# Solve and recurrence four slots later, and the weights' remainders on GpSimd, in a hybrid delta-rule and sparse-attention block

## The chip, the cores and the metric

The program runs on the eight cores of one Trainium2 chip. Core c computes the block's output for its own 128 tokens; each core holds the sequence up to those tokens, and all weights. A core has TensorE (PE, with its weight loads as PEld), VectorE (DVE), ScalarE (ACT), GpSimd (POOL) and SyncE (SP), which here issues the DMAs; each executes its own list of instructions in order, and they meet at semaphores. The metric is the device time in microseconds of the slowest core.

## What is computed

A block of width 1024 over 1024 tokens: a modulated RMS norm, one wide projection, and two branches that are gated and merged. The sparse-attention branch is done before the stage of this change. The other branch is the gated delta rule, for 8 heads of width 128. Cut to what matters:

```python
qkv = causal_dwconv_silu(concatenate([qa, ka, va]), conv_w)     # 4 taps, then SiLU
qa, ka = l2norm(qa) * 128 ** -0.5, l2norm(ka)
a_mat = where(strict, einsum('id,jd->ij', kb, k) * gamma, 0)    # kb = k * beta, per chunk
sol = triangular_solve(a_mat + eye, rhs, lower=True)            # unit lower triangle
def step(S, xs):                                                # over the chunks, in order
    v_new = u_n - w_n @ S
    o = qg_n @ S + attn_n @ v_new
    S = S * exp(dl_n) + kd_n.T @ v_new
ya = (rms_norm(o) * silu(za)) @ w_o_gdn
out = (sigmoid(ga) * ya + sigmoid(gb) * yb) @ w_out ; x = rms_norm(x + gate * out)
```

The kernel takes chunks of 128 tokens, so a head has 8 tiles, 8 systems of 128x128 and 8 steps of the state.

## The kernel before, in words

`phase_delta` does this branch. Its order is written out by hand in slots: each engine's block loops `for slot in range(END)`, asks for each head h what is due at `u = slot - 24 * h`, and emits it. Slots are no times; they only set each engine's own order, and the semaphores do the rest. Below, block n means slots 24n to 24n+23. PE takes slots in pairs: first the projection of both slots, then the fill matmuls, the recurrence, and then what the heads have due.

**Projection (PE).** In block n head n is projected, K in slots 0 to 7 of the block, V in 8 to 15, Q (only the last 132 tokens) in 20 to 23. Slots 16 to 19 hold no projection. Weights are split in two: `w_hi` is the weight rounded to fp16 (`cast`, ACT, L1269), `w_lo` the remainder weight minus `w_hi` in bf16 (`rest`, L1090); a product is three matmuls (`three`, L113 to L115). Pieces are numbered m = 3n (K), 3n+1 (V), 3n+2 (Q). The fp32 weights arrive by SP's `load(m)` into two buffers (it waits for the remainder of m-2), the halves have three buffers. Before, DVE takes the remainders of V and Q, POOL those of K.

**After the projection.** ACT evicts to `raw` and scales the last tap; DVE adds three taps (`convolve`, L1340): for K in slots 8, 9, 10, for V in 17, 19, 22. In slot 12 PE forms the products of K with itself (L1569), DVE takes their diagonals (`lengths`) and scales (`scales`, L1369 to L1374) and in slots 14 and 15 writes the eight systems (`system`, L1385). SP writes the diagonal 16x16 blocks to DRAM and loads them back spread out (`diagonal`, slot 15); POOL inverts them by 15 rounds of two small operations (`substitute`, slot 16, L1156 and L1158), after two operations of 1024 columns (`spans`, L1166 and L1170) for the next head's decays. `base_ok` says that POOL is done. For the last head DVE does the inversion itself (`last_base`, slots 192 to 199).

**The solve** of head h lies in block h+1. DVE expands the inverses (`expand`, L1412 to L1419, waits for `base_ok`), then come three doublings, in each of which PE does a `middle` product and an `outer` product, with a small DVE or ACT step after each: middle16 (L1609), `x16` on DVE (L1505), outer16 (L1618), subtraction and transposes on DVE (L1492, L1439), middle32 (L1625), copies on ACT (L1288), outer32 (L1632), subtraction and transposes (L1480, L1439), middle64 (L1638), a copy on ACT (L1284), outer64 (L1644) and a subtraction (L1473). PE has these at u = 34, 36, 38, 40, 42, 44, slots 10 to 20 of block h+1. Around them V is transposed (`turn_v`, L1580, u = 42) and K (`turn_k`, L1586, u = 44), and DVE scales them (`values`, `keys`, L1401 and L1362).

**The recurrence** of head h then runs for 24 steps of two slots each (`step_of`, from u = 44, odd heads 46), three steps for each tile: one PE product, then DVE (`residual`, L1445), one PE product (L1659), then ACT (`normal`, L1253), one PE product (L1678), then DVE (`advance`, L1454). Two heads run side by side.

**Fill.** In blocks 0 to 3 PE also computes a gate chunk in slots 14 to 21, into PSUM bank 0; ACT takes it out in slot 22 (L1321, with a table load), and the next block's K projection waits for that (`filled`), as it writes the same bank.

**The tail.** From slot 192 no projection is left; the last two heads' recurrence, the last solve, the last gate and the first part of the merge's product (slots from MEET) run there, then `phase_merge`.

Of the kernel before, what the change touches and what calls it, by code (L numbers as in the profile page):

```python
# [975 lines left out]
def phase_delta(nc, g):  # L976
# [6 lines left out]
    with ExitStack() as ctx:  # L983
# [53 lines left out]

        def step_of(h, u):

            e = u - FIRST - 2 * (h % 2)  # L1040
            return e // 2 if e >= 0 and e % 2 == 0 and e // 2 < 3 * NT else None
# [25 lines left out]
        NORM = SLOTS * (EARLY - 1) + FIRST + 2 + 6 * NT + 4  # L1067
# [15 lines left out]
        by_pool = lambda m: m >= 2 and m % 3 == 0  # L1083

        def rest(ops, engine, m):

            engine.wait_ge(w_cast, m + 1)
            if m:
                engine.wait_ge(w_ready, m)
            ops.tensor_tensor(w_lo[:, m % 3], w32[:, m % 2], w_hi[:, m % 3], ALU.subtract).then_inc(w_ready, 1)  # L1090
# [4 lines left out]
        def _(sp):  # L1095
# [30 lines left out]
            for slot in range(END):  # L1126
                if slot % 8 == 6 and AHEAD <= slot // 8 + 3 < PIECES:
                    load(slot // 8 + 3)
# [14 lines left out]
        def _(pool):  # L1143
# [18 lines left out]

            def spans(h):
# [9 lines left out]
            for slot in range(END):  # L1173
                if slot % 8 == 5 and 3 <= slot // 8 + 2 < PIECES and by_pool(slot // 8 + 2):
                    rest(nc.gpsimd, pool, slot // 8 + 2)
# [16 lines left out]
                if slot % SLOTS == 16 and slot < SLOTS * H:  # L1192
                    if slot // SLOTS + 1 < H:
                        spans(slot // SLOTS + 1)
                        substitute(slot // SLOTS)

        @block.scalar
        def _(act):
# [72 lines left out]
            for slot in range(END):  # L1271
# [7 lines left out]
                for h in heads(slot):  # L1279
                    u = slot - SLOTS * h  # L1280
                    if u == 42:
# [3 lines left out]
                    if u == 38:  # L1285
# [14 lines left out]
                if slot % 8 == 4 and 3 <= slot // 8 + 2 < PIECES:  # L1300
                    cast(slot // 8 + 2)
# [22 lines left out]
        def _(dve):  # L1324
# [135 lines left out]
            for slot in range(END):  # L1460
# [7 lines left out]
                for h in heads(slot):  # L1468
                    u = slot - SLOTS * h
                    if u == 44:  # L1470
# [16 lines left out]
                    if u == 36:  # L1487
# [12 lines left out]
                    if u == 35:  # L1500
# [7 lines left out]
                    if u == (33 if h in (0, H - 1) else 31):  # L1508
# [10 lines left out]
                    if u in (44, 45):  # L1519
                        keys(h, u - 44)  # L1520
# [15 lines left out]
                if slot % 8 == 5 and 3 <= slot // 8 + 2 < PIECES and not by_pool(slot // 8 + 2):  # L1536
                    rest(nc.vector, dve, slot // 8 + 2)

        @block.tensor
        def _(pe):  # L1540
# [198 lines left out]
            for slot in range(0, END, 2):  # L1739
# [227 lines left out]
```

## Time and profile before

| | |
|---|---|
| median of 3 runs | 688.48 us (686.28 to 691.12) |
| profiled execution, its own time | 688.3 us |
| its span on the slowest core, core 5 | 686.5 us (cores: 674.9 to 686.5) |
| PE busy | 596.1 us, 87% |
| DVE busy | 412.0 us, 60% |
| ACT busy | 276.1 us, 40% |
| POOL busy | 177.1 us, 26% |
| DVE remainders (L1090) | 14, 17.2 us |
| POOL remainders (L1090) | 7, 14.9 us, 2128 ns each |

The delta stage of core 5 lies between about 250 and 652 us of the span. In the lists below, a row of the timeline gives the start, the length, the engine, the line, the operation and, in brackets, how long the engine had stood idle and what ended it. Busy shares are means over stages, so the reading goes by stretches: block 5, for example, starts at 466.39 us (its K projection), its products end at 493.79, and block 6 starts at 509.07.

### The profile page before, as it was taken

Reading aid. Unit: us, or ns where it says so; the run is one execution under the profiler, and the core shown is the slowest. Engines: PE = TensorE matmul, PEld = TensorE weight load, DVE = VectorE, ACT = ScalarE, POOL = GpSimd, SP = SyncE. Lnnn points to the kernel's source line nnn. Section 1 sums busy time; section 2 is a strip of 40 time slices with the busy share of each in tenths; the row PEclk is TensorE's granted clock in tenths of the full one; section 3 lists DMA queues with packets and bytes.
Section 4 is the critical chain, followed back from the end, with each engine's and each line's share of the span. In section 5 each row is a group of like instructions: output and inputs, shape, how many; then the busy total and the mean of one; then the engine's idle time right before and its main releaser. Section 6 shows DMA issues by size and latency. Waiting matters only on the chain. (4 is left out here: it accounts for less than half of the span.)

```text
span 686.5 us, 11437 instructions; the slowest of 8 cores (674.9 to 686.5 us)
## 1 busy us (share of the span) xinstructions
PE 596.1 (87%) x4438; PEld 372.8 (54%) x4438; DVE 412.0 (60%) x899; ACT 276.1 (40%) x460; POOL 177.1 (26%) x273
## 2 busy tenths in 40 slices
PE   0599789899999889979898998999989899787875
PEld 0356338754678535445465565576665666556432
DVE  2456689999444016466476466684884957865222
ACT  3445423493343006342543453555443563523110
POOL 0100100372220022534823434244245341001000
PEclk9969899999999999989998999999999999989989
DMA  8989335438300250533624316225122230260350
GB/s 231 292 288 295 140 122 193 180 125 301 128 32 2 82 199 32 136 118 95 211 63 102 148 64 134 114 65 125 30 82 79 66 95 1 68 243 1 123 214 31
DMA packets 29734, 86.72 MB, mean 126 GB/s; under 512 B 11656, under 2 KB 13168, under 8 KB 23408
## 3 DMA queue, kind: packets, MB, share of 16 engines
q1 hardware_dynamic: 29680, 85.99, 39.2%
q8 instruction: 35, 0.57, 0.4%
q14 instruction: 19, 0.16, 0.1%
HBM read 84.88 MB, written 1.09 MB: 125 GB/s over the span
## 5 line engine op out<-in xcount | busy, mean ns | idle before, releaser
L113 PE MATMUL ps<-g_h_hi,g_w_hi 128*128 128x512 f16 (+2 forms) x368 | 131.8, 365 | 12.3 <-ACT g_late L1321 7.4
L115 PE MATMUL ps<-g_h_hi,g_w_lo 128*128 128x512 f16 (+2 forms) x368 | 131.9, 365 | 0.0
L114 PE MATMUL ps<-g_h_lo,g_w_hi 128*128 128x512 f16 (+2 forms) x368 | 131.9, 365 | 0.0
L113 PEld LDWEIGHTS ps<-g_h_hi,g_w_hi 128*128 128x128 f16 (+1 forms) x368 | 37.5, 102 | 46.8 <-issue 11.4
L1253 ACT ACTIVATE c_n_sb<-ps,c_s_neg 128x128 f32<-128x128 f32 x56 | 20.6, 367 | 94.4 <-PE ps L1659 84.1
L115 PEld LDWEIGHTS ps<-g_h_hi,g_w_lo 128*128 128x128 bf16 (+1 forms) x368 | 37.3, 101 | 38.3 <-issue 4.8
L1156 POOL TENSOR_TENSOR c_base<-g_late,c_base 128x120 f32<-128x120 f32 (+14 forms) x105 | 38.4, 366 | 70.4 <-DMA g_late<-diagonal_blocks 61.4
L114 PEld LDWEIGHTS ps<-g_h_lo,g_w_hi 128*128 128x128 f16 (+1 forms) x368 | 37.4, 102 | 32.1 <-issue 5.3
L1158 POOL TENSOR_TENSOR c_base<-c_base 128x120 f32<-128x120 f32 (+14 forms) x105 | 39.6, 377 | 8.2
L1445 DVE SCALAR_TENSOR_TENSOR c_r_sb<-ps,g_decays,c_vs 128x128 f32<-128x128 f32 x56 | 19.4, 347 | 35.1 <-PE ps L1654 35.0
L1090 POOL TENSOR_TENSOR g_w_lo<-g_w,g_w_hi 128x1024 bf16<-128x1024 f32 x7 | 14.9, 2128 | 92.5 <-ACT g_w_hi L1269 92.5
L1340 DVE SCALAR_TENSOR_TENSOR c_ky<-c_raw,g_cols,c_ky 128x1024 f32<-128x1024 f32 x24 | 30.7, 1280 | 13.2 <-ACT c_ky L1225 12.2
L1090 DVE TENSOR_TENSOR g_w_lo<-g_w,g_w_hi 128x1024 bf16<-128x1024 f32 x14 | 17.2, 1226 | 28.1 <-ACT g_w_hi L1269 28.1
L1340 DVE SCALAR_TENSOR_TENSOR c_vy<-c_raw,g_cols,c_vy 128x1024 f32<-128x1024 f32 x24 | 32.9, 1369 | 0.3
L1454 DVE SCALAR_TENSOR_TENSOR c_state<-c_state,g_decays,ps 128x128 f32<-128x128 f32 x48 | 16.5, 343 | 25.6 <-PE ps L1678 25.3
L1659 PE MATMUL ps<-c_r_sb,c_t 128*128 128x128 f32 x112 | 23.9, 296 | 8.8 <-DVE c_r_sb L1445 8.8
L1221 ACT COPY c_raw<-ps 128x512 f32<-128x512 f32 x32 | 18.5, 577 | 30.7 <-PE ps L115 30.5
L1712 PE MATMUL ps<-g_ring,g_h_own 128*128 128x512 f32 x64 | 30.6, 605 | 0.0
L1166 POOL TENSOR_TENSOR g_late<-g_late,g_csum 128x1024 f32<-128x1024 f32 x8 | 15.3, 1911 | 59.0 <-DMA g_late<-cumulative_sums 59.0
L1654 PE MATMUL ps<-c_state,c_ky 128*128 128x128 f32 x112 | 22.8, 286 | 6.1 <-DVE c_state L1454 6.1
L121 PE MATMUL ps<-g_late,g_const 128*8 128x128 f32 x48 | 7.2, 320 | 23.9 <-DVE g_late L445 23.9
L156 PE MATMUL ps<-g_ring,g_h_own 128*128 128x512 f32 x64 | 27.8, 592 | 0.0
(306 smaller groups left out, 1315.4 us busy)
## 6 DMA issues: line engine op xcount, KB each, us to landing
g_ring<-in_w_own SPq DMA_DIRECT2D x38, 1024.0 KB, 7.6
g_w<-in_w_kv SPq DMA_DIRECT2D x24, 512.0 KB, 9.2
a_ada<-in_w_mod SPq DMA_DIRECT2D x8, 1024.0 KB, 8.8
g_late<-diagonal_blocks SPq DMA_DIRECT2D x32, 256.0 KB
a_xt<-in_xt_dram SPq DMA_DIRECT2D x8, 512.0 KB, 11.1
g_late<-cumulative_sums SPq DMA_DIRECT2D x8, 512.0 KB, 4.3
g_w<-in_w_latent SPq DMA_DIRECT2D x1, 1024.0 KB, 14.8
b_uk<-in_uk_dram SPq DMA_DIRECT2D x1, 1024.0 KB, 8.2
```

The source lines that it names most:

```text
L113: pe.matmul(out, a_hi, b_hi, start=first, stop=False)
L114: pe.matmul(out, a_hi, b_lo, start=False, stop=False)
L115: return pe.matmul(out, a_lo, b_hi, start=False, stop=last)
L156: last = nc.tensor.matmul(out, rows(half * HALF_K + k), g.ring[:, s % RING, k], start=(half == 0 and k == 0), stop=(half == 1 and k == HAL ...
L1090: ops.tensor_tensor(w_lo[:, m % 3], w32[:, m % 2], w_hi[:, m % 3], ALU.subtract).then_inc(w_ready, 1)
L1156: nc.gpsimd.tensor_tensor(part, table[:, j, :, j + 1:BASE], tc[:, :, j:j + 1].broadcast_to([P, NT, left]), ALU.mult).then_inc(sub, 1)
L1158: nc.gpsimd.tensor_tensor(tc[:, :, j + 1:BASE], tc[:, :, j + 1:BASE], part, ALU.subtract).then_inc(sub, 1)
L1253: nc.scalar.activation(n_sb[:, c], at(6 + c, 1), ACT.Copy, scale=(s_neg if i else s_pos)[:, i, h:h + 1]).then_inc(n_ok[c], 1)
L1340: nc.vector.scalar_tensor_tensor(out=y, in0=came, scalar=taps[:, tap:tap + 1], in1=y, op0=ALU.mult, op1=ALU.add).then_inc(conv, 1)
L1654: mm(at(6 + c, 0), ky[:, h % 4, tok], state[:, c], start=True, stop=True).then_inc(ks[c], 1)
L1659: last = mm(at(6 + c, 1), t2[:, h % 3, i], r_sb[:, c], start=True, stop=True)
L1712: last = mm(bank(FILL_BANK[n]), g.h_own[:, k], g.ring[:, s % RING, k % HALF_K], start=(k == 0), stop=(k == KD - 1))
```

## The change

The solve, `turn_v`, `turn_k`, `values`, `keys` and the recurrence of a head are put 4 slots later, those of the last head 2 slots (`later`); `v = u - later(h)` stands where `u` stood. NORM, TURN and MEET follow head 5 and move by 4 slots. `scores`, `turn_q`, the taps, the products and the systems stay. All remainders are POOL's, in slots 8 (Q of this block), 13 (K of the next) and in slot 16 (V of the next) between `spans` and `substitute`. The load of V's weights moves from slot 14 to slot 10, its cast from slot 20 to slot 16.

```diff
+        def later(h):
+            return 4 if h + 1 < H else 2
...
-            e = u - FIRST - 2 * (h % 2)
+            e = u - FIRST - later(h) - 2 * (h % 2)
...
-        NORM = SLOTS * (EARLY - 1) + FIRST + 2 + 6 * NT + 4
+        NORM = SLOTS * (EARLY - 1) + FIRST + later(EARLY - 1) + 2 + 6 * NT + 4
...
-                if slot % 8 == 6 and AHEAD <= slot // 8 + 3 < PIECES:
-                    load(slot // 8 + 3)
+                m = slot // SLOTS * 3 + {6: 3, 10: 4, 22: 5}.get(slot % SLOTS, PIECES)
+                if AHEAD <= m < PIECES:
+                    load(m)
...
+            def rest(m):
+                pool.wait_ge(w_cast, m + 1)
+                nc.gpsimd.tensor_tensor(w_lo[:, m % 3], w32[:, m % 2], w_hi[:, m % 3], ALU.subtract).then_inc(w_ready, 1)
...
-                if slot % 8 == 5 and 3 <= slot // 8 + 2 < PIECES and by_pool(slot // 8 + 2):
-                    rest(nc.gpsimd, pool, slot // 8 + 2)
+                m = slot // SLOTS * 3 + {8: 2, 13: 3}.get(slot % SLOTS, PIECES)
+                if 3 <= m < PIECES:
+                    rest(m)
...
                         spans(slot // SLOTS + 1)
+                        rest(slot // SLOTS * 3 + 4)
                         substitute(slot // SLOTS)
...
-                if slot % 8 == 4 and 3 <= slot // 8 + 2 < PIECES:
-                    cast(slot // 8 + 2)
+                m = slot // SLOTS * 3 + {4: 2, 12: 3, 16: 4}.get(slot % SLOTS, PIECES)
+                if 3 <= m < PIECES:
+                    cast(m)
...
-                    if u == (33 if h in (0, H - 1) else 31):
+                    if v == (33 if h in (0, H - 1) else 31):
                         expand(h)
...
-                if slot % 8 == 5 and 3 <= slot // 8 + 2 < PIECES and not by_pool(slot // 8 + 2):
-                    rest(nc.vector, dve, slot // 8 + 2)
...
-                    if u == 44:
+                    if v == 44:
                         outer64(h)
```

In the same way `u` becomes `v` for the other steps of the solve on PE, DVE and ACT, for `turn_v`, `turn_k`, `values` and `keys`.

## Rows read from the trace of the kernel before

**Rows 1.** Windows, core 5: stretch, width, busy of PE, PEld, DVE, ACT, POOL, PEclk, DMA.

```profile
451.78:466.39 14.61, 13.49 (x168) 11.12 (x166) 13.21 (x45) 5.28 (x12) 7.66 (x4) 0.88 0.29 77
...
466.39:493.79 27.40, 26.39 (x198) 16.08 (x196) 16.38 (x32) 13.49 (x25) 10.25 (x30) 1.00 0.31 78
493.79:509.07 15.28, 12.55 (x168) 9.80 (x166) 14.63 (x44) 6.57 (x13) 7.61 (x4) 1.00 0.29 74
509.07:536.60 27.53, 26.30 (x198) 16.14 (x196) 16.41 (x33) 13.67 (x25) 10.47 (x30) 1.00 0.27 78
536.60:552.51 15.91, 13.49 (x168) 11.13 (x166) 14.55 (x45) 6.72 (x13) 6.62 (x4) 0.89 0.26 72
552.51:579.98 27.47, 26.30 (x198) 16.15 (x196) 16.38 (x32) 13.60 (x25) 10.23 (x30) 1.00 0.22 58
579.98:593.50 13.52, 12.27 (x168) 9.70 (x165) 12.62 (x44) 4.62 (x11) 0.00 (x0) 1.00 0.06 7
```

**Rows 2.** Waits of PE, 253 to 596 us: total, times, longest.

```profile
PE ps L113 <- ACT g_late L1321: 7.4, 3, 2.5
```

**Rows 3.** Waits of DVE, 253 to 596 us.

```profile
DVE g_late L1412 <- POOLq L1161: 8.5, 4, 3.2
```

**Rows 4.** Timeline of PE in block 5.

```profile
485.42 0.49 PE L1659 MATMUL ps<-c_r_sb,c_t 128*128 128x128 f32 x2 [0.68 <-DVE c_r_sb L1445]
...
498.65 0.49 PE L1659 MATMUL ps<-c_r_sb,c_t 128*128 128x128 f32 x2 [1.21 <-DVE c_r_sb L1445]
...
505.72 1.15 PE L1586 MATMUL ps<-g_const,c_ky 128*128 128x128 f32 x7
506.80 1.14 PE L1644 MATMUL ps<-c_t,c_corner 64*64 64x64 f32 x16
```

**Rows 5.** Timeline of DVE in block 5.

```profile
489.78 0.85 DVE L1505 TENSOR_TENSOR c_x<-ps,g_const 64x256 f32<-64x256 f32 x2
...
491.85 0.85 DVE L1492 TENSOR_TENSOR c_t<-c_t,ps 64x256 f32<-64x256 f32 x2 [0.84 <-PE ps L1618]
492.74 0.88 DVE L1439 STREAM_TRANSPOSE c_flip<-c_t 32x256 f32<-32x256 f32 x2
...
495.69 2.12 DVE L1369 TENSOR_SCALAR c_sse<-c_ssk 128x8 f32<-128x8 f32 x1
...
498.76 2.15 DVE L1385 SCALAR_TENSOR_TENSOR c_a_t<-ps,c_s_pos,c_gam 128x128 f32<-128x128 f32 x8
...
503.34 1.41 DVE L1340 SCALAR_TENSOR_TENSOR c_vy<-c_raw,g_cols,c_vy 128x1024 f32<-128x1024 f32 x1
```

**Rows 6.** Timeline of POOL in block 5.

```profile
495.65 2.12 POOL L1090 TENSOR_TENSOR g_w_lo<-g_w,g_w_hi 128x1024 bf16<-128x1024 f32 x1 [12.75 <-ACT g_w_hi L1269]
...
501.32 2.35 POOL L1170 TENSOR_TENSOR g_late<-g_late,g_const 128x1024 f32<-128x1024 f32 x1
...
512.78 0.52 POOL L1156 TENSOR_TENSOR c_base<-g_late,c_base 128x120 f32<-128x120 f32 x1 [7.88 <-DMA g_late<-diagonal_blocks]
```

**Rows 7.** Line L1340, V's taps: shortest, median, longest in ns, first and last start.

```profile
L1340 DVE SCALAR_TENSOR_TENSOR c_vy<-c_raw,g_cols,c_vy x24: 1268/1276/3185, 273.4 to 594.4; 128x1024 f32<-128x1024 f32 x24
```

**Rows 8.** Timeline of ACT, at the end of block 1 and in block 5.

```profile
325.87 1.28 ACT L1321 ACT_TABLE_LOAD   x1
327.16 0.60 ACT L1321 ACTIVATE g_late<-ps 128x512 f32<-128x512 f32 x1
...
504.54 0.58 ACT L1284 COPY c_corner<-ps 64x512 f32<-64x512 f32 x1 [2.41 <-PE ps L1638]
```

**Rows 9.** Timeline of DVE at the start of the tail.

```profile
593.04 1.14 DVE L1362 TENSOR_TENSOR c_kd<-ps,g_decays 128x512 f32<-128x512 f32 x2
...
597.83 0.28 DVE L1434 TENSOR_TENSOR c_base<-g_late,c_base 128x120 f32<-128x120 f32 x1 [1.34 <-DMA g_late<-diagonal_blocks]
```

**Rows 10.** Timeline of PE in the tail, two heads side by side.

```profile
626.26 0.49 PE L1654 MATMUL ps<-c_state,c_ky 128*128 128x128 f32 x2 [0.51 <-DVE c_state L1454]
...
627.19 0.49 PE L1659 MATMUL ps<-c_r_sb,c_t 128*128 128x128 f32 x2 [0.22 <-DVE c_r_sb L1445]
```

More of the change, by code:

```diff
@@ L1081, in filled @@
             engine.wait_ge(fill_ok, n + 1)
[L1083 to L1090, printed above, removed]
         block = ctx.enter_context(nc.Block())
@@ L1280, in _ @@
                     u = slot - SLOTS * h
-                    if u == 42:
+                    v = u - later(h)
+                    if v == 42:
                         act.wait_ge(xm, 3 * h + 3)
@@ L1284, in _ @@
                         nc.scalar.copy(x64, short(2)[64:128]).then_inc(x_ok, 1)
-                    if u == 38:
+                    if v == 38:
                         act.wait_ge(xm, 3 * h + 2)
@@ L1469, in _ @@
                     u = slot - SLOTS * h
-                    if u == 44:
+                    v = u - later(h)
+                    if v == 44:
                         dve.wait_ge(tx, 3 * h + 3)
@@ L1473, in _ @@
                         nc.vector.tensor_tensor(low, low, short(3)[0:64], ALU.subtract).then_inc(t_ok, 1)
-                    if u in (42, 43):
-                        values(h, u - 42)
-                    if u == 40:
+                    if v in (42, 43):
+                        values(h, v - 42)
+                    if v == 40:
                         dve.wait_ge(tx, 3 * h + 2)
@@ L1486, in _ @@
                         flip_blocks(flip64, h, 0, 1, 1, 0).then_inc(flip_ok, 1)
-                    if u == 36:
+                    if v == 36:
                         dve.wait_ge(tx, 3 * h + 1)
@@ L1499, in _ @@
                         flip_blocks(flip32, h, 2, 2, 2, 0).then_inc(flip_ok, 1)
-                    if u == 35:
+                    if v == 35:
                         dve.wait_ge(xm, 3 * h + 1)
@@ L1518, in _ @@
                         scales(h)
-                    if u in (44, 45):
-                        keys(h, u - 44)
+                    if v in (44, 45):
+                        keys(h, v - 44)
                     if u in (8, 9, 10):
@@ L1752, in _ @@
                     u = slot - SLOTS * h
+                    v = u - later(h)
                     for half in range(HALVES):
-                        if u == 44:
+                        if v == 44:
                             turn_k(h, half)
-                        if u == 42:
+                        if v == 42:
                             turn_v(h, half)
@@ L1763, in _ @@
                         turn_q(h)
-                    if u == 44:
+                    if v == 44:
                         outer64(h)
-                    if u == 42:
+                    if v == 42:
                         middle64(h)
-                    if u == 40:
+                    if v == 40:
                         outer32(h)
-                    if u == 38:
+                    if v == 38:
                         middle32(h)
-                    if u == 36:
+                    if v == 36:
                         outer16(h)
-                    if u == 34:
+                    if v == 34:
                         middle16(h)
```

## The prediction

> **What bounds the kernel now.** I read the busy times first, then the windows of blocks 4 to 7, cut at the end of K's products in slot 12 [rows 1]. In the first part of a block (slots 0 to 12) PE is busy for 26.30 to 26.39 of 27.40 to 27.53 us; in the second part (slots 14 to 23) for 12.27 to 13.49 of 13.52 to 15.91. So PE is the bound in the first part, where K's and V's matmuls hide every latency; the second part has little projection and no fill, and there the solve's short chains between PE, DVE and ACT show as idle time of PE. That idle, width less busy, is 1.12, 2.73, 2.42 and 1.25 us in blocks 4 to 7, together 7.52. The first parts of blocks 5 to 7 have 1.01, 1.23 and 1.17, together 3.41. In blocks 1 to 3 the fill covers the second part, and one wait stands out: K's projection waits 7.4 us in three times for ACT's eviction of the gate [rows 2].
>
> What holds PE in the first part is read on DVE: `expand` waits for POOL's inversion, 8.5 us in four times [rows 3]; behind it on DVE stands the `residual` for which PE waits 0.68 us in block 5 [rows 4]; then outer16 comes a little too early for `x16`. In the second part PE's longest wait of block 5 is again a `residual`, 1.21 us at 498.65 [rows 4], and its cause is odd: the 8-column scaling before it on DVE took 2.12 us, from 495.69 to 497.81 [rows 5], just as long as POOL's remainder from 495.65 to 497.77 [rows 6]. An operation of DVE can stand still while POOL works.
>
> **The change, part by part.** The sum is made against the profiled execution's 688.3 us (span 686.5 and 1.8 around it); the median of the runs is 688.48, practically the same.
>
> *The waits that go.* `expand` moves from slot 7 to slot 11, behind POOL's end, and DVE no longer takes a remainder in slot 5. middle16 and outer16 leave the first part, so their wait goes too. Price: the first part's idle of blocks 5 to 7, -3.41 us [rows 1]; bounds -3.4 and 0 (if slots 8 to 12 on DVE get late in another way). PE's work there stays: middle16 and outer16 leave it, `turn_k` and outer64 of the head before come in, 1.15 and 1.14 us [rows 4].
>
> *The remainders taken off DVE* as such give nothing: DVE is busy for some 16.4 of 27.4 us in first parts [rows 1] and has no work waiting in slots 5 and 21 that PE needs.
>
> *The solve in the thin slots.* Now outer16, middle32, outer32 and middle64 all fall into slots 16 to 22, where before the first two doublings began in dense slots. In blocks 1 to 3 the fill stands between every two of them and covers the DVE step. In blocks 4 to 7 nothing does. `x16` takes 0.85 us and now stands behind four of the eight systems (2.15 us for eight) [rows 5]; middle32 waits for 0.85 of subtraction and 0.88 of transposes [rows 5], of which PE covers the recurrence's products. I estimate waits of 0.7 at outer16, 1.1 at middle32, and 0.5 for a `residual` or outer32, 2.3 a block, 9.2 in all, against the 7.52 that the second parts have today: +1.7. Bounds: 1.1 a block, as block 4 has today (-3.1), and 3.5 (+6.5), the DVE steps 0.85 + 0.85 + 0.88 with a `residual` of 0.9 uncovered.
>
> *V's remainder on POOL.* It now runs after `spans`, at about slot 17, 2.12 us [rows 6]. For POOL it is hidden: it stands 7.88 us before the loaded blocks come [rows 6]. For DVE it is not: V's taps (slots 17 and 19, 1.28 us each) read two SBUF operands, as `spans` does, and their longest took 3185 ns against a median of 1276 [rows 7], 1.9 us more; in block 5 a tap that met the end of `spans` took 1.41 [rows 5]. Behind the taps stand the subtraction and the transposes that middle64 needs. Bounds: 0, if the taps fall beside it, and 2.1 us in each of blocks 4 to 6 (+6.4; blocks 1 to 3 have the fill as cover, and block 7 no remainder of V). I take a third, 0.7 a block, as only one of the two taps can meet it and PE has `turn_v` to do meanwhile: +2.1. The Trainium skill, "SBUF — State Buffer", section "Who interferes with whom", states it as a rule: a Vector instruction with two SBUF inputs and a GpSimd instruction that reads SBUF exclude each other for the whole instruction. The rows agree; by the rule alone, with a full meeting in each of the six blocks, this term would be 12.7 us instead of 2.1; what of it the fill does not cover is the slower rival below.
>
> *The gate's eviction.* ACT has it in slot 22, and now x64's copy stands before it there, which waits for middle64, PE's last work of slot 22. From the end of middle64 to K's projection: 0.58 + 1.28 + 0.60 us [rows 8] and some 0.2 of hand-overs, 2.66, against 7.4 / 3 = 2.46 [rows 2]; three times +0.2: +0.6. Bounds 0 and +2.
>
> *The loads.* SP's `load` of V's weights now waits for Q's remainder, which stands behind `substitute` on POOL; behind it on SP wait the decays' row and the diagonal's DMAs. In block 5 POOL ends its inversion by slot 10, so nothing gets late: 0, at most +1 where it does. Its cast on ACT needs V's projection of this block (it overwrites the half's buffer), which PE ends with slot 15: 0, as it then stands behind finished work.
>
> *The tail.* PE's work of the last block is less by head 6's `turn_k` and outer64 (2.3 us), which move behind slot 192, so the tail starts that much earlier and has that much more. In front of `last_base` DVE now has head 6's `keys` (1.14) and its subtraction, where it had 1.34 of waiting for the blocks before [rows 9]; the last solve starts one pair of slots later in the order, and a pair costs 627.19 - 626.26 = 0.93 us [rows 10]. I take 0.93 and half of `keys`, +1.5. Bounds: -1.4 (the 2.3 are hidden behind `last_base`) and +3.7 (all of `keys`, a late block load, 0.85, and two pairs).
>
> Sum: -3.4 + 1.7 + 2.1 + 0.6 + 1.5 = +2.5; 688.3 + 2.5 = **690.8 us**.
>
> **Rivals.** *Faster.* POOL's remainder falls into its wait for the blocks and beside the taps, the second parts keep their idle of 7.52, and the moved 2.3 us are hidden behind `last_base`: -3.4 + 0.6 - 0.5 = -3.3, 685.0; with block 4's idle in every second part, 682. For it: POOL has 7.9 us to wait there. Against it: four dependent steps lie in the thin slots instead of three. Chance 0.28.
>
> *Slower, by the taps.* Place: DVE, slots 17 and 19 of blocks 4 to 6, with POOL's remainder of V before or between them. Price 2.1 us a block, 6.4 instead of 2.1, and the longer idle brings TensorE's clock down once more: blocks 4 and 6 show 0.88 and 0.89 of full speed in their second parts, blocks 5 and 7 1.00 [rows 1]; part of the work then runs at 1.2 GHz instead of 2.4, and PE is busy for 13.49 us there, not for 12.3 to 12.6; one more us in two or three blocks. Together 690.8 + 4.3 + 2 = 697. It decides if POOL's remainder starts before DVE is through with the second tap. Chance 0.17.
>
> *No change in the sum, by the cast.* ACT waits in slot 16 for V's weights, and x32's copies stand behind it; then outer32 gets late in all of blocks 1 to 6, some 0.5 each: 693. Against it, the load has six slots, over 10 us. Chance 0.05.
>
> **The numbers.** My forecast has 0.50. The range: the faster rival reaches down to 682, the slower up to 698 or 700, the forecast's bounds to 684 and 697; 682.5 to 698 leaves out 2 in 10. A change of 1%, 6.9 us, is about what can be told from none. Faster by more (below 681.6) needs most lower bounds at once: 0.10. Slower by more (above 695.2): most of the slower rival and a tenth of the forecast's upper end, 0.16. Within: 0.74.
>
> **What would show it.** Right: DVE's wait for POOL's end is gone, and first parts of blocks 5 to 7 have under 0.4 us of idle; PE waits before outer16 and middle32 in blocks 4 to 7; one V tap a block is over 1.5 us long; K's projection of blocks 2 to 4 still waits 2.5 to 2.7 for the gate; the recurrence of head 7 starts 1 to 2 us later after T, the end of block 7's products, than before. Wrong: second parts as short as block 7's today, or V's taps never long (then it is faster); or second parts of 18 us and a clock of 0.9 in each (then slower).

## The result, and the profile after

The changed kernel takes 706.91 us (704.42 to 707.37 over four runs) against 688.48 us for the kernel before (686.28 to 691.12 over three runs): a ratio of 1.026, interval 1.020 to 1.031. A fourth run of the kernel before took 763.31 us in a slower state of the chip, and runs in that state are left out here and in every ratio below. The changed kernel is slower by some 18 us, where 2.5 were forecast. The profiled execution took 706.62 us, with a span of 704.8 on core 4.

First the table by stages, worked out from PE's timeline on each of the eight cores, median over the cores, in us. A second part runs from T(n), the end of K's products of block n, to the first matmul of K's next projection, a first part from there to T(n+1). The "tail" has two parts: from T(7) to the last head's middle16, and from there to the end of the recurrence. The experiments stand in the same table.

```
                    first    second parts of blocks                first parts of    tail
                    part 1   1     2     3     4     5     6       5     6     7     to m16, to end
before              29.7     19.4  20.1  21.3  14.6  15.2  16.7    27.2  26.9  26.7  30.9  41.0
after               24.5     21.9  21.1  22.2  18.6  18.7  18.7    25.2  25.4  25.2  35.3  47.1
e1  POOL part       30.2     19.4  20.1  21.3  15.0  18.7  15.6    26.4  26.4  26.6  30.8  41.0
e2  shift           24.9     25.1  21.1  22.2  18.8  18.9  18.9    25.2  25.4  25.2  35.7  47.9
e3  V on DVE        26.9     23.1  21.1  22.2  18.5  18.8  18.9    25.2  25.4  25.3  35.7  48.0
e4  POOL held       24.8     20.8  21.1  22.2  15.9  16.6  15.6    25.2  25.4  25.2  36.3  44.5
e5  e4, old tail    25.4     20.8  21.1  22.2  15.9  19.8  18.4    26.8  26.3  26.6  29.8  42.1
e6  e4, warm        24.8     20.8  21.1  22.2  16.1  15.8  15.6    25.2  25.6  25.2  35.1  47.5
e7  e4, base early  24.5     20.8  21.1  22.2  15.9  16.6  15.6    25.6  25.4  25.3  35.0  44.2
e8  before, Q       28.5     19.4  20.1  21.3  14.6  19.0  13.9    26.7  26.5  27.5  30.2  41.6
e9  before, K held  27.2     19.4  20.1  21.3  14.4  14.8  14.6    26.8  26.7  27.3  30.6  41.0
e10 e5, K held      23.3     20.2  21.1  22.2  15.6  18.1  18.3    26.9  26.5  26.6  30.7  42.3
e11 e10, Q          21.2     20.2  21.1  22.2  15.4  17.7  18.3    27.3  28.1  26.6  29.4  42.4
e12 e9, Q, head 0   25.5     18.8  17.5  21.5  14.3  14.9  14.4    26.6  26.6  27.0  30.0  41.0
```

After against before: first parts gain, 5.2 us in block 1 and 2.0, 1.5 and 1.5 in blocks 5 to 7; second parts lose 2.5, 1.0, 0.9, 4.0, 3.5 and 2.0; the tail loses 4.4 and 6.1. Together +14 by the medians, and +18 in the time of the slowest core. Block 1 differs widely by core (first part 22.7 to 30.4, second part 20.8 to 27.5): on core 4, the slowest, it takes 30.4 and 25.4 us and so loses, where the medians gain.

The windows of core 4 for blocks 4 to 6 answer to [rows 1]: stretch, width, busy of PE, PEld, DVE, ACT, POOL, granted clock, DMA share, GB/s.

```profile
456.07:474.95 18.88, 15.38 (x212) 12.73 (x209) 17.03 (x43) 6.72 (x13) 12.26 (x8) 0.82 0.37 68
474.95:500.20 25.25, 25.25 (x155) 15.62 (x154) 13.17 (x32) 13.56 (x25) 11.01 (x29) 1.00 0.26 79
500.20:518.94 18.74, 15.66 (x210) 12.98 (x209) 16.68 (x43) 6.64 (x13) 11.30 (x6) 0.82 0.23 57
518.94:544.34 25.40, 25.40 (x155) 15.71 (x154) 12.84 (x32) 13.59 (x25) 11.53 (x31) 1.00 0.32 87
```

First parts have no idle time of PE left. Second parts have 3.5 and 3.1 us of it (18.88 less 15.38, 18.74 less 15.66), and in each the granted clock is 0.82, part of the work at 1.2 GHz instead of 2.4; before, it was 0.88 in block 4 and 1.00 in block 5. The waits of PE from 253 to 616 us say for whom it is late (total, times, longest):

```profile
PE ps L113 <- ACT g_late L1327: 8.0, 3, 2.7
PE ps L1604 <- ACT c_q_junk L1246: 6.8, 1, 6.8
PE ps L1623 <- DVE c_x L1512: 5.4, 5, 3.6
PE ps L1659 <- DVE c_state L1460: 4.7, 4, 2.2
PE ps L1630 <- DVE c_flip L1445: 4.3, 4, 1.2
PE ps L1664 <- DVE c_r_sb L1451: 4.0, 3, 2.5
```

The gate's eviction is what was forecast, 8.0 in three where [rows 2] has 7.4. The other rows but one are DVE's steps of the solve and the recurrence. DVE's wait for POOL's queue [rows 3] is gone from DVE's list. Now block 5: DVE, then POOL, then PE (start, us, engine, line, operation; in brackets the idle time before it).

```profile
507.63 0.88 DVE L1445 STREAM_TRANSPOSE c_flip<-c_t 32x256 f32<-32x256 f32 x2
508.54 2.35 DVE L1346 SCALAR_TENSOR_TENSOR c_vy<-c_raw,g_cols,c_vy 128x1024 f32<-128x1024 f32 x1
510.92 0.35 DVE L1451 SCALAR_TENSOR_TENSOR c_r_sb<-ps,g_decays,c_vs 128x128 f32<-128x128 f32 x1
...
511.44 2.73 DVE L1346 SCALAR_TENSOR_TENSOR c_vy<-c_raw,g_cols,c_vy 128x1024 f32<-128x1024 f32 x1
...
514.36 0.85 DVE L1487 TENSOR_TENSOR c_t<-c_t,ps 32x256 f32<-32x256 f32 x2
```

```profile
507.89 1.91 POOL L1168 TENSOR_TENSOR g_late<-g_late,g_csum 128x1024 f32<-128x1024 f32 x1 [3.30 <-DMA g_late<-cumulative_sums]
509.88 3.21 POOL L1172 TENSOR_TENSOR g_late<-g_late,g_const 128x1024 f32<-128x1024 f32 x1
513.05 3.11 POOL L1163 TENSOR_TENSOR g_w_lo<-g_w,g_w_hi 128x1024 bf16<-128x1024 f32 x1
```

```profile
505.47 1.12 PE L1623 MATMUL ps<-c_t,c_x 64*64 64x32 f32 x32 [0.55 <-DVE c_x L1512]
...
508.56 0.69 PE L1630 MATMUL ps<-c_flip,c_a_t 32*32 32x32 f32 x32 [0.97 <-DVE c_flip L1445]
...
511.32 0.80 PE L1664 MATMUL ps<-c_r_sb,c_t 128*128 128x128 f32 x2 [1.27 <-DVE c_r_sb L1451]
```

Two of V's taps take 2.35 and 2.73 us instead of 1.28 [rows 7], beside POOL's spans and V's remainder. What counts stands behind the first: the `residual` (L1451), for which PE waits 1.27 us. The products that follow run at the lower clock (0.80 us, where the same step behind a wait takes 0.49 in [rows 4], at 1.00). Of the three operations of POOL only the last is new there; the spans were there before.

### The profile page after: what moved, and what is told of

It reads as the page before. It is cut to its first block and busy times, and to the rows that moved or that the text cites. A ratio compares the mean times of both kernels' runs of the same rounds, so it can differ in the third digit from the quotient of the medians.

```text
span 704.8 us, 11416 instructions; the slowest of 8 cores (685.8 to 704.8 us)
## 1 busy us (share of the span) xinstructions
PE 609.0 (86%) x4438; PEld 385.0 (55%) x4438; DVE 410.9 (58%) x885; ACT 275.8 (39%) x460; POOL 205.4 (29%) x287
## 5 line engine op out<-in xcount | busy, mean ns | idle before, releaser
L113 PE MATMUL ps<-g_h_hi,g_w_hi 128*128 128x512 f16 (+2 forms) x368 | 134.2, 370 | 13.0 <-ACT g_late L1327 8.0
L114 PE MATMUL ps<-g_h_lo,g_w_hi 128*128 128x512 f16 (+2 forms) x368 | 133.7, 369 | 0.0
L1163 POOL TENSOR_TENSOR g_w_lo<-g_w,g_w_hi 128x1024 bf16<-128x1024 f32 x21 | 49.6, 2363 | 97.7 <-ACT g_w_hi L1273 97.7
L1346 DVE SCALAR_TENSOR_TENSOR c_ky<-c_raw,g_cols,c_ky 128x1024 f32<-128x1024 f32 x24 | 31.4, 1307 | 30.9 <-ACT c_ky L1229 29.9
L1153 POOL TENSOR_TENSOR c_base<-g_late,c_base 128x120 f32<-128x120 f32 (+14 forms) x105 | 35.1, 334 | 44.1 <-DMA g_late<-diagonal_blocks 35.5
L1346 DVE SCALAR_TENSOR_TENSOR c_vy<-c_raw,g_cols,c_vy 128x1024 f32<-128x1024 f32 x24 | 47.1, 1964 | 0.5
L1451 DVE SCALAR_TENSOR_TENSOR c_r_sb<-ps,g_decays,c_vs 128x128 f32<-128x128 f32 x56 | 19.4, 348 | 44.4 <-PE ps L1659 44.1
L1155 POOL TENSOR_TENSOR c_base<-c_base 128x120 f32<-128x120 f32 (+14 forms) x105 | 34.2, 325 | 8.2
L1664 PE MATMUL ps<-c_r_sb,c_t 128*128 128x128 f32 x112 | 25.5, 317 | 6.1 <-DVE c_r_sb L1451 6.1
L1225 ACT COPY c_raw<-ps 128x512 f32<-128x512 f32 x32 | 18.4, 576 | 30.8 <-PE ps L115 30.8
L1659 PE MATMUL ps<-c_state,c_ky 128*128 128x128 f32 x112 | 25.1, 315 | 5.8 <-DVE c_state L1460 5.2
L1659 PEld LDWEIGHTS ps<-c_state,c_ky 128*128 128x128 f32 x112 | 20.8, 215 | 15.2 <-DVE c_state L1460 8.0
L1664 PEld LDWEIGHTS ps<-c_r_sb,c_t 128*128 128x128 f32 x112 | 20.9, 217 | 14.8 <-DVE c_r_sb L1451 9.9
## 6 DMA issues: line engine op xcount, KB each, us to landing
g_w<-in_w_latent SPq DMA_DIRECT2D x1, 1024.0 KB, 14.5
```

What stands on the lines that cost most here:

```text
L113: pe.matmul(out, a_hi, b_hi, start=first, stop=False)
L114: pe.matmul(out, a_hi, b_lo, start=False, stop=False)
L1153: nc.gpsimd.tensor_tensor(part, table[:, j, :, j + 1:BASE], tc[:, :, j:j + 1].broadcast_to([P, NT, left]), ALU.mult).then_inc(sub, 1)
L1155: nc.gpsimd.tensor_tensor(tc[:, :, j + 1:BASE], tc[:, :, j + 1:BASE], part, ALU.subtract).then_inc(sub, 1)
L1163: nc.gpsimd.tensor_tensor(w_lo[:, m % 3], w32[:, m % 2], w_hi[:, m % 3], ALU.subtract).then_inc(w_ready, 1)
L1346: nc.vector.scalar_tensor_tensor(out=y, in0=came, scalar=taps[:, tap:tap + 1], in1=y, op0=ALU.mult, op1=ALU.add).then_inc(conv, 1)
```

## The experiments

Three theories: "meeting" (POOL's operations hold DVE up in second parts), "thin slots" (the solve's chain is itself too long where no fill covers it) and "tail".

**e1: the POOL part alone.**

```
         def later(h):
-            return 4 if h + 1 < H else 2
+            return 0
```

> Edit: the changed kernel with the solve and the recurrence back in their old slots; all remainders on GpSimd, with the earlier load and cast of the values' weights, stay. Theory 'meeting' (GpSimd's elementwise work, the spans and the values' remainder, holds up DVE's operations in the second part of a block, and that is most of the loss): the taps of V are long here too, mean near 1.9 us as in the changed kernel (before 1.37), and expand, back in slot 7, waits some 2 us a block longer for GpSimd, whose inversion starts behind the remainder; 700 us (695 to 706). Rival 'thin slots' (the solve's chain alone is too long where no fill covers it): the chain has its old place, so no more than the wait for GpSimd is left, 690 to 694. Rival 'tail' (most of the loss comes behind block 7): as 'thin slots', and T7 to the end of the recurrence is back at 72 us from 82.

Ratio 1.000 (0.996 to 1.004). The remainders, loads and casts cost nothing and give nothing that can be told in the time. V's taps are long, a mean of 1.62 us on the slowest core, and the second parts of blocks 4 and 6 stay at 15.0 and 15.6 (block 5 is at 18.7, as on some cores of before). A long tap is not by itself a price.

**e2: the shift alone.** Remainders, loads and casts as before.

```
             for slot in range(END):
-                m = slot // SLOTS * 3 + {8: 2, 13: 3}.get(slot % SLOTS, PIECES)
-                if 3 <= m < PIECES:
-                    rest(m)
+                if slot % 8 == 5 and 3 <= slot // 8 + 2 < PIECES and by_pool(slot // 8 + 2):
+                    rest(nc.gpsimd, pool, slot // 8 + 2)
...
                         spans(slot // SLOTS + 1)
-                        rest(slot // SLOTS * 3 + 4)
```

> Edit: solve and recurrence four slots later as in the changed kernel; remainders, loads and casts as before (values' remainder on DVE in slot 21, GpSimd has only K's). Theory 'meeting': the second parts of blocks 4 to 6 fall from 18.7, 18.7 and 18.5 us to 16 or less, V's taps go back to a mean of 1.4 us, and the first parts stay short; only the tail's 10 us stay: 693 us (690 to 698). Rival 'thin slots': second parts of blocks 4 to 6 stay at 18 us or more, 702 to 707. Rival 'tail': T7 to the end of the recurrence 82 us as in the changed kernel, whatever the blocks do.

Ratio 1.026 (1.018 to 1.034): the whole loss. The theory "meeting" in the form that blames V's remainder falls, for POOL has no such remainder here. Block 5 on core 4, DVE, POOL and PE:

```profile
496.95 2.43 DVE L1345 SCALAR_TENSOR_TENSOR c_vy<-c_raw,g_cols,c_vy 128x1024 f32<-128x1024 f32 x1
499.41 0.35 DVE L1450 SCALAR_TENSOR_TENSOR c_r_sb<-ps,g_decays,c_vs 128x128 f32<-128x128 f32 x1
```

```profile
493.95 1.92 POOL L1170 TENSOR_TENSOR g_late<-g_late,g_csum 128x1024 f32<-128x1024 f32 x1 [0.95 <-DMA g_late<-cumulative_sums]
495.95 2.35 POOL L1174 TENSOR_TENSOR g_late<-g_late,g_const 128x1024 f32<-128x1024 f32 x1
```

```profile
499.82 0.79 PE L1665 MATMUL ps<-c_r_sb,c_t 128*128 128x128 f32 x2 [1.36 <-DVE c_r_sb L1450]
```

One tap meets the spans alone, and the same `residual` is late by about the same amount (1.36 us for 1.27). The shift has put the taps of V behind the steps of the first two doublings, in time with the spans, and ahead of a step that PE waits for.

**e3: V's remainder back on DVE.**

```
                 pool.wait_ge(w_cast, m + 1)
+                pool.wait_ge(w_ready, m)
...
                         spans(slot // SLOTS + 1)
-                        rest(slot // SLOTS * 3 + 4)
...
+                if slot % SLOTS == 21 and slot // SLOTS + 1 < H:
+                    m = slot // SLOTS * 3 + 4
+                    dve.wait_ge(w_cast, m + 1)
+                    dve.wait_ge(w_ready, m)
+                    nc.vector.tensor_tensor(w_lo[:, m % 3], w32[:, m % 2], w_hi[:, m % 3], ALU.subtract).then_inc(w_ready, 1)
```

> Edit: the changed kernel with the values' remainder alone put back on DVE, slot 21; the spans stay where they are on GpSimd. Theory 'meeting': the remainder is the larger half of what the taps meet, so the second parts of blocks 4 to 6 get 2 to 3 us shorter each and V's taps fall to a mean of 1.5 us: 697 us (693 to 701). Rival 'thin slots': the remainder was beside other waits, 704 to 707. Rival 'tail': 706, with T7 to the end of the recurrence at 82 us.

Ratio 1.025 (1.014 to 1.036). V's remainder on POOL costs nothing that can be told, neither here nor in e1.

**e4: POOL held until V's second tap.**

```
                     if slot // SLOTS + 1 < H:
+                        pool.wait_ge(conv, 3 * (3 * (slot // SLOTS) + 1) + 2)
                         spans(slot // SLOTS + 1)
```

> Edit: the changed kernel, but GpSimd starts the spans, the values' remainder and the inversion of a block only when DVE has done the second tap of V (slot 19); nothing changes its engine. GpSimd ended its inversion 10 us ahead of expand in block 5, so it has the time. Theory 'meeting': scalings, expand and the first two taps take their short times (0.17, 0.42 and 1.28 us), the wait for x16 in block 1 goes (3.6 us on core 4), second parts of blocks 4 to 6 fall by 2.5 us or more each; the tail's 10 us stay: 694 us (690 to 699). Rival 'thin slots': the second parts stay at 18 us, 704 to 708. Rival 'late GpSimd': expand waits for the inversion again, first parts 2 us longer, over 706.

Ratio 1.008 (1.003 to 1.013): more than half of the loss is gone by one wait. Block 5 on core 1: the spans start behind the tap, the tap is short, and PE has no wait for the `residual` and half of the one for the transposes, 0.46 for 0.97.

```profile
496.32 1.28 DVE L1347 SCALAR_TENSOR_TENSOR c_vy<-c_raw,g_cols,c_vy 128x1024 f32<-128x1024 f32 x1
```

```profile
499.52 1.91 POOL L1168 TENSOR_TENSOR g_late<-g_late,g_csum 128x1024 f32<-128x1024 f32 x1 [7.13 <-DVE c_vy L1347]
```

```profile
496.35 1.07 PE L1631 MATMUL ps<-c_flip,c_a_t 32*32 32x32 f32 x32 [0.46 <-DVE c_flip L1446]
```

Second parts of blocks 4 to 6 fall by 2.7, 2.1 and 3.1 us, and the second part of block 1 to 20.2 to 20.8 on every core. There, in the changed kernel on core 4, `expand` had met K's remainder (POOL, 308.06 to 310.19) and the scalings the spans (310.67 to 315.79), ahead of `x16`, for which PE waited 3.6 us:

```profile
308.69 1.77 DVE L1421 TENSOR_TENSOR g_late<-g_late,g_const 128x256 f32<-128x256 f32 x1
...
311.52 1.87 DVE L1375 TENSOR_SCALAR c_sse<-c_ssk 128x8 f32<-128x8 f32 x1
...
313.67 2.15 DVE L1379 TENSOR_TENSOR c_s_pos<-c_rec,g_beta 128x8 f32<-128x8 f32 x1
```

What e4 still loses stands for the most part in the tail: 36.3 + 44.5 us, where before has 30.9 + 41.0.

**e5: e4 without the shift of the last heads.**

```
-            return 4 if h + 1 < H else 2
+            return (4, 4, 4, 4, 2, 2, 0, 0)[h]
...
+                        if slot // SLOTS < 6:
-                        pool.wait_ge(conv, 3 * (3 * (slot // SLOTS) + 1) + 2)
+                            pool.wait_ge(conv, 3 * (3 * (slot // SLOTS) + 1) + 2)
```

> Edit: on top of e4 (GpSimd held), the shift of solve and recurrence falls off towards the end: four slots for heads 0 to 3, two for heads 4 and 5, none for 6 and 7 (GpSimd is not held in block 6). Theory 'tail' (what e4 still loses comes from the shift of the last heads): from T7, the end of block 7's products, to the last middle16 back at 31 us from 36.3, and from there to the end of the recurrence 41 from 44.5; blocks 6 and 7 give back some 1.4 us each in their first parts: 690 us (686 to 694). Rival (the tail of e4 is long for the work that comes before it, not for the shift): 695 to 697.

Ratio 1.008 (1.005 to 1.010). The tail is back, 29.8 + 42.1 us against 80.8 in e4, as "tail" said. The time is not, a miss for that theory's 690 us, for blocks 5 and 6 lose what it gives: a shift by two slots makes second parts of 19.8 and 18.4. On core 0 in block 5 a scaling of 8 columns meets K's remainder, with the `residual` behind it; DVE, then POOL:

```profile
493.78 2.12 DVE L1381 TENSOR_TENSOR c_s_pos<-c_rec,g_beta 128x8 f32<-128x8 f32 x1
```

```profile
493.74 2.13 POOL L1163 TENSOR_TENSOR g_w_lo<-g_w,g_w_hi 128x1024 bf16<-128x1024 f32 x1 [11.82 <-ACT g_w_hi L1275]
```

**e6: e4 with work for an idle PE in the tail.**

```
+            def warm(k, n):
+                for _ in range(n):
+                    mm(bank(k), ident, g.const[:, 0:BANK], start=True, stop=True)
...
+                if slot == SLOTS * H + 4:
+                    pe.wait_ge(kd_ok, 2 * H - 2)
+                    warm(4, 3)
+                if slot == SLOTS * H + 6:
+                    warm(4, 1)
+                if slot == SLOTS * H + 14:
+                    warm(4, 2)
+                if slot == SLOTS * H + 24:
+                    pe.wait_ge(x_ok, 2 * H)
+                    warm(2, 2)
```

> Edit: on top of e4, eight matmuls of 512 columns that nobody reads are put on PE behind block 7 where it waits in e4: three ahead of slot 196, one at 198, two at 206, two at 216. Theory 'clock' (behind the last middle16 the time over 41.0 us is PE at the lower granted clock, which falls after PE has idled): the granted clock is 1.00 there on most cores, middle16 to the end of the recurrence falls from 44.5 (44 to 48 by core) to 42 or less: 693 us (690 to 696). Rival (PE waits for others there and the clock costs nothing): 696 to 699, with the added matmuls in the sum.

Ratio 1.009 (1.006 to 1.012): a miss. The added matmuls hold the clock at 0.90 to 1.00 in the last 15 us or so ahead of middle16 (0.79 on core 0 of e4), but behind it only core 7 keeps 1.00, and the others take 46.0 to 48.1 us to the end, where e4 has 44.0 to 48.1. The cores tell something all the same. The 30 us behind middle16, in windows of 15, on core 4 of e4 (47.2 us to the end) and on core 7 of e6 (43.9):

```profile
607.30:622.30 15.00, 13.55 (x180) 11.87 (x181) 9.70 (x23) 3.64 (x9) 0.00 (x0) 0.74 0.15 62
622.30:637.30 15.00, 12.61 (x64) 10.27 (x64) 5.98 (x18) 4.51 (x11) 3.28 (x2) 0.69 0.00 0
```

```profile
605.30:620.30 15.00, 12.77 (x195) 10.19 (x196) 9.66 (x23) 3.64 (x9) 0.00 (x0) 1.00 0.23 87
620.30:635.30 15.00, 13.02 (x73) 8.90 (x71) 6.35 (x20) 5.07 (x14) 3.27 (x2) 1.00 0.00 1
```

At full clock all through, and with four added matmuls inside (two pieces of 1.98 us, L1747), it is 43.9 us to the end; at 0.74 and 0.69 it is 47.2. The cores of e4 with 0.89 and 0.77 lie at 44.0, the one with 0.71 and 0.61 at 48.1. What full clock gives without the added matmuls, one core of e7 shows.

**e7: e4 with the last inversion two slots earlier on DVE.**

```
-        LAST_BASE = {SLOTS * H + n: range(2 * n, min(2 * n + 2, BASE - 1)) for n in range(BASE // 2)}
+        LAST_BASE = {SLOTS * H - 2 + n: range(2 * n, min(2 * n + 2, BASE - 1)) for n in range(BASE // 2)}
```

> Edit: on top of e4, DVE begins the last block's inversion two slots earlier (slot 190, not 192), ahead of head 6's values and keys; the solve itself keeps its slots. Theory 'DVE's order' (the inversion starts 4.6 us later after T7 than before, because head 6's subtraction, which waits for outer64, and its keys stand before it): it ends 2 to 3 us earlier, and T7 to middle16 falls from 36.3 to 34: 693.5 us (690 to 696). Rival (PE's own work in the slots up to 204 sets middle16): 696, with T7 to middle16 at 36.

Ratio 1.006 (1.003 to 1.008), not to be told from e4. The way to middle16 falls by 1.3 us, 36.3 to 35.0, of the 2.3 expected: DVE's order is a part of that loss, the smaller one. It is not 1.3 everywhere: on cores 0 and 4 the way takes 40.2 and 38.4 us, as DVE, two slots earlier, there stands 5.45 and 4.84 us before the blocks that DMA loads back, and PE waits 7.52 and 6.91 us for `values` behind it.

Core 6 of this run has the full clock all through behind middle16, with no added matmul, and takes 41.7 us to the end, where before takes 41.0. Its first 30 us:

```profile
609.41:624.41 15.00, 12.40 (x203) 10.46 (x203) 10.64 (x25) 3.63 (x9) 0.00 (x0) 1.00 0.21 72
624.41:639.41 15.00, 12.16 (x64) 8.51 (x64) 6.09 (x22) 5.63 (x16) 3.27 (x2) 1.00 0.01 2
```

The cores of e7 with 0.89 and 0.77 lie at 44.0 to 44.3, as in e4, so the edit itself changes nothing in this stretch. Of the 6.1 us that the changed kernel lost there (47.1 for 41.0), 5.4 thus go with the clock. This rests on one core, and why the clock did not fall on it is not shown.

**e8: the kernel before with Q's weights loaded early in block 0.**

```
+                if slot == 14:
+                    load(5)
-                if slot % 8 == 6 and AHEAD <= slot // 8 + 3 < PIECES:
+                if slot % 8 == 6 and AHEAD <= slot // 8 + 3 < PIECES and slot != 22:
```

> Edit: the kernel before; in block 0 alone the load of Q's weights for block 1 (SP, slot 22, behind the diagonal's transfers) is issued in slot 14, ahead of them. In block 1 ACT waits 6.5 to 10 us for that transfer before, and PE 1.2 to 4.7 us behind it at the scores of head 0; the changed kernel has the same wait, 1.2 to 6.8 us, so neither edit of the change made it. Theory 'late issue': the wait goes, the first part of block 1 falls from 29.7 to 26 or 27 us: 685.5 us (683 to 688). Rival (the transfer is slow for the traffic beside it, or the wait turns into one for K's weights): 688 to 690.

Ratio 0.999 (0.996 to 1.002), a miss: the first part of block 1 falls to 28.5 us, not to 26 or 27. The wait for the transfer goes from PE's list in block 1, and one for the expansion of head 0 takes its place, 0.8 to 3.0 us on the eight cores.

**e9: the kernel before, K's remainder held until the scalings are done.**

```
                 if slot % 8 == 5 and 3 <= slot // 8 + 2 < PIECES and by_pool(slot // 8 + 2):
+                    pool.wait_ge(s_ok, 4 * (slot // SLOTS + 1))
                     rest(nc.gpsimd, pool, slot // 8 + 2)
```

> Edit: the kernel before, with one wait on GpSimd: K's remainder (slot 13) starts only when DVE has done the block's scalings. In the profile of before a scaling of 8 columns took 2.12 us beside this remainder in blocks 5 and 6 on nearly every core, and second parts there run from 14.5 to 19.4 us. Theory 'meeting' (any operation of GpSimd on 128 x 1024 that meets a short step of DVE's chain costs PE that step): the scalings take 0.2 us, the second parts of blocks 5 and 6 fall to 14 to 15 us on every core: 2 to 3 us less, 0.995 to 0.997 of before. Rival (before's long second parts come from elsewhere; the changed kernel's loss alone is the meeting): 0.999 to 1.002, second parts as before.

Ratio 0.992 (0.988 to 0.995). One wait on POOL makes the kernel before faster by 0.8%: its scaling of 2.12 us beside a remainder [rows 5, 6] was the same kind of meeting. By the medians the second parts of blocks 5 and 6 give 2.5 us of this, as expected; another 2.5 stand in the first part of block 1, where PE's wait for Q's load is gone on four of the eight cores, which was not forecast and which no run explains. This run also shows when a meeting is free. Block 5 on core 3: POOL is late by design and its spans now meet a tap of V, which takes 2.87 us; yet PE has two waits in that second part, 15.1 us long: one is for ACT, ahead of the tap, and the other, 0.21, is all that the tap can have cost.

```profile
492.09 2.13 POOL L1090 TENSOR_TENSOR g_w_lo<-g_w,g_w_hi 128x1024 bf16<-128x1024 f32 x1 [13.57 <-DVE c_s_neg L1375]
...
496.80 2.35 POOL L1170 TENSOR_TENSOR g_late<-g_late,g_const 128x1024 f32<-128x1024 f32 x1
```

```profile
497.36 2.87 DVE L1341 SCALAR_TENSOR_TENSOR c_vy<-c_raw,g_cols,c_vy 128x1024 f32<-128x1024 f32 x1
```

```profile
495.72 0.46 PE L1675 MATMUL ps<-c_n_sb,c_attn 128*128 128x128 f32 x2 [1.11 <-ACT g_late L1257]
...
501.20 1.14 PE L1587 MATMUL ps<-g_const,c_ky 128*128 128x128 f32 x7 [0.21 <-DVE c_vs L1402]
```

In this order the subtraction and the transposes for middle64 are done before the tap; in the shifted order a `residual` and, further on, that subtraction stand behind it.

**e10: e5 with K's remainder held as in e9.** The edit is that of e9, put ahead of `rest(m)` where `m % 3 == 0`.

> Edit: on top of e5 (shift of 4, 4, 4, 4, 2, 2, 0, 0 slots, spans held until V's second tap), K's remainder on GpSimd also waits for the block's scalings. In e5 the second part of block 5 took 19.8 us, with a scaling of 2.12 us ahead of a residual for which PE waits; block 6 took 18.4 with a V tap of 2.3 to 2.7 beside spans that are not held there. Theory 'meeting': block 5 falls to 16 us, block 6 stays or falls a little: 3 to 5 us less than e5, 1.001 (0.998 to 1.004) of before. Rival 'thin slots' (a shift of two slots makes the solve's chain too long there by itself): block 5 stays over 19, 1.007.

Ratio 1.005 (1.003 to 1.007), between the two. Block 5 falls from 19.8 to 18.1, not to 16. With no meeting left in it on core 1, DVE and PE:

```profile
492.12 2.16 DVE L1395 SCALAR_TENSOR_TENSOR c_a_t<-ps,c_s_pos,c_gam 128x128 f32<-128x128 f32 x8
494.20 0.34 DVE L1464 SCALAR_TENSOR_TENSOR c_state<-c_state,g_decays,ps 128x128 f32<-128x128 f32 x1
```

```profile
494.59 0.78 PE L1663 MATMUL ps<-c_state,c_ky 128*128 128x128 f32 x2 [1.75 <-DVE c_state L1464]
```

The eight systems of the next head, 2.16 us in one piece, stand ahead of `advance`: "thin slots" holds for a shift by two, by DVE's order alone.

**e11: e10 with Q's load of e8.**

> Edit: e10 with the load of Q's weights for block 1 issued in slot 14 of block 0, as in e8. In e8 the wait behind that load went, but a wait for the expansion of head 0 took its place (PE 2.3 to 3.0 us); here the expansion stands four slots later. Theory (two waits stood one behind the other in block 1, and each hides what the other's removal gives): the first part of block 1 falls to 23 us on every core (25.4, 21.5 to 29.9, in e5), 2 us better than e10: 0.998 (0.994 to 1.001). Rival (the load is no longer what holds block 1): as e10.

Ratio 0.999 (0.996 to 1.001). The first part of block 1 falls to 21.2 us from 23.3: the early load is worth its 2 us once the expansion of head 0 is not in the way, as expected.

**e12: e9 with Q's load of e8, and head 0 alone two slots later.**

```
         def later(h):
-            return 4 if h + 1 < H else 2
+            return 0 if h else 2
```

> Edit: e9 with Q's early load of e8 and with head 0 alone two slots later (its expansion in slot 11 of block 1); all other heads in their old slots, remainders as before. Theory (the gain of the shift in block 1 is head 0's wait for GpSimd's inversion, and nothing else of the shift is needed): first part of block 1 at 24 to 25 us from 29.7, second parts of blocks 5 and 6 as in e9: 6 us less than before, 0.990 to 0.993. Rival (block 1's gain needs all remainders off DVE or the full four slots): 0.995 to 0.998, as e9.

Ratio 0.985 (0.983 to 0.987), 682.92 us: faster than both kernels, by more than expected. Part of the surplus is in block 2, whose second part takes 17.5 us where all others have 20 or 21. PE's waits for the gate's eviction, core 1:

```profile
PE ps L113 <- ACT g_late L1329: 3.6, 2, 2.5
```

Two waits where [rows 2] has three. The expansion of head 0 still costs PE 2.8 us in slot 11 on this core (0 to 2.9 over the cores), so that head 0 could be later still; that was not tried.

## Why the prediction was wrong, step by step

- **The waits that go** (-3.4). The waits went, as said, and blocks 5 to 7 gave 5.0. But by the medians only 1.8 of it is idle time (0.90, 0.56 and 0.36 before, none after), half of the 3.41 that core 5 showed; the rest is PE's busy time, some 1 us less in each first part (25.25 to 25.40 for 26.30 to 26.39), where the prediction said that PE's work stays. Block 1 gave another 5.2, which the sum did not have at all. The core that was read hides it: there `expand` waits only 0.2 of its 8.5 us in block 1, but on five others 0.8 to 3.5, and PE behind it up to 3.8. Beside it PE's wait at the scores behind Q's load and the clock after it play in, and e8, e11 and e12 show that these stand in one another's way; why that load came earlier on most cores of the changed kernel was not found out.
- **The remainders taken off DVE** (0) and **the loads** (0): right, as far as e1's interval of 0.4% either way can tell.
- **The solve in the thin slots** (+1.7). With the meetings with the spans taken away (e4), the second parts of blocks 4 to 6 are 1.6 us in sum over those of before: about what was forecast for four blocks, but not by its mechanism. The waits before outer16 and middle32 came as said, 0.55 and 0.97 in the changed kernel for 0.7 and 1.1. The term, though, prices idle time, 2.3 us a block, and the second parts of before held a meeting of their own, so e9, where that is gone, is what to compare with. At the same granted clock, 1.00, PE idles 1.80, 2.17 and 1.80 us on core 7 of e4 and 1.72, 2.21 and 1.74 on core 6 of e9, and the parts take 14.8, 15.0 and 14.8 us there and 14.4, 14.5 and 14.4 here. So the shift by four slots adds next to no idle time in these parts once the spans are held. The 1.5, 1.8 and 1.0 us by which e4's medians lie over e9's are PE's busy time, for the most part at a lower clock (0.89, 0.80 and 0.89 for 1.00, 0.89 and 1.00); why the clock is lower on the other cores is not shown.
- **V's remainder on POOL** (+2.1, bounds 0 and 6.4). This step failed, in its cause. The remainder costs nothing that can be told (e1, e3). The taps do get long, and it is 7.9 us in blocks 4 to 6 (after less e4; some 4 of it idle time of PE, the rest busy time at a lower clock), close to the slower rival's 6.4 and 2; but the spans make it, which were on POOL all along, and the shift makes it matter by bringing the taps and the spans together and a `residual` behind the taps. The rule that the prediction cites from the Trainium skill, "SBUF — State Buffer", "Who interferes with whom", agrees with the traces on the taps, which meet POOL, and on the eight systems, which read one of their inputs from PSUM and keep their 2.15 us beside POOL in e9. Two SBUF inputs are not needed for a meeting, though: the scaling L1369 has one and took 2.12 us beside a remainder [rows 5, 6]. What it would have charged, every meeting at its length, e1 and e9 contradict: a meeting costs what PE waits for behind it.
- **The gate's eviction** (+0.2 in each of three): 2.67 for 2.66. Right.
- **The tail** (+1.5, bounds -1.4 and 3.7). The largest miss, and the second step that failed: 10.5, which holds block 7's share of the thin slots too. Head 6's keys and the later pair were sized too small, and the wait for outer64 and the clock were not seen. DVE begins `last_base` behind head 6's subtraction, which waits for outer64 in its new place:

```profile
607.12 0.68 DVE L1480 TENSOR_TENSOR c_t<-c_t,ps 64x512 f32<-64x512 f32 x1 [0.98 <-PE ps L1649]
607.72 0.68 DVE L1368 TENSOR_TENSOR c_kd<-ps,g_decays 128x512 f32<-128x512 f32 x1
...
608.90 0.28 DVE L1440 TENSOR_TENSOR c_base<-g_late,c_base 128x120 f32<-128x120 f32 x1
```

  That is 20.1 us after T(7), where [rows 9] has 17.9 (597.83 less 579.98). PE then waits for a `residual` among the pieces of `last_base`, and its next work is slow:

```profile
612.22 0.49 PE L1664 MATMUL ps<-c_r_sb,c_t 128*128 128x128 f32 x2 [2.51 <-DVE c_r_sb L1451]
...
615.41 1.94 PE L1692 MATMUL ps<-g_ring,g_sc_col 128*32 128x512 f32 x8
617.28 2.08 PE L1700 MATMUL ps<-g_late,g_const 128*128 128x512 f32 x2
```

  The strips took 1.06 us in the pieces before. The clock, which the prediction charged to second parts only, was some half of what the tail lost: in the windows of 15 us behind middle16, core 4 of the changed kernel and core 1 of the kernel before:

```profile
623.38:638.38 15.00, 13.57 (x180) 11.89 (x181) 9.68 (x23) 3.64 (x9) 0.00 (x0) 0.73 0.15 62
638.38:653.38 15.00, 12.61 (x64) 10.14 (x63) 5.98 (x18) 4.51 (x11) 3.28 (x2) 0.70 0.00 0
```

```profile
599.50:614.50 15.00, 12.92 (x206) 10.77 (x205) 10.93 (x27) 5.37 (x15) 1.81 (x1) 1.00 0.33 111
614.50:629.50 15.00, 12.32 (x62) 8.26 (x63) 5.15 (x19) 5.08 (x13) 1.47 (x1) 1.00 0.06 17
```

  e5 shows that the shift of the last heads is what makes all of it; e7 gives 1.3 us to DVE's order ahead of middle16, and its core 6 puts 5.4 of the 6.1 us behind middle16 down to the clock. How the other 3 us ahead of middle16 divide stays open.
- **The chances.** The slower rival had its place (V's taps) and about its price right, and its sign came too: second parts of 18.6 to 18.7 us, at a clock of 0.82 on core 4. Its cause was wrong. In block 5 POOL's remainder does start before DVE is through with the second tap (513.05 against 514.17), but e2 has the whole loss without that remainder. It also left out the tail. With 10.5 for the tail's 1.5 its 697 would have been 706; that this is near the 706.91 measured is in part luck, as what block 1 gained and lost is in neither sum.

## What to carry to other kernels

An instruction that moves is also moved against the work of an engine that can hold it up, here GpSimd: before moving, list what GpSimd does in the new slots, and ask what the critical engine waits for behind each DVE instruction that could meet it. Such meetings are cheap to move, by one wait on GpSimd where it has time to spare (e4 took the changed kernel from a ratio of 1.026 to 1.008, e9 the kernel before to 0.992), and harmless where nothing urgent stands behind. And the tail of a pipelined loop is priced by itself: there nothing covered a late step, and the clock behind middle16 fell from 1.00 to some 0.7.

## What the runs showed of the hardware

- A DVE operation on 8 columns (0.17 us in e9) took up to 2.15 us beside a GpSimd operation of 2.34, with one SBUF input (L1375, 1.87; L1369, 2.12 [rows 5]) as well as with two (L1379, 2.15). Both sides lengthen: a tap took 2.35 for 1.28, and the span beside it 3.21 for 2.35.
- Idle time of PE cost twice: in the second parts of the changed kernel 3.5 and 3.1 us of idle time came with a clock of 0.82, and PE was busy for 15.4 and 15.7 us; with the same order on PE at 1.00 (core 7 of e4) it was busy for 13.0, 12.9 and 13.0. PE's waits alone do not tell the clock: in block 4 of e4 they are 0.32, 1.19 and 0.21 us on core 0 and on core 7 alike, and the granted clock of the part is 0.89 on the one and 1.00 on the other.
- Filling PE's idle time with matmuls that nobody reads held the clock at 0.90 to 1.00 for some 15 us, left it at 0.77 to 0.79 in the next 15 us on seven of eight cores, and did not make the kernel faster (e6).
